# Cached attention of the sample tokens with stationary queries, reversed keys and a running scan

### Which function is being tuned?

```python
def stick_breaking(q, k, v, bias, q_start):
    z = jnp.einsum('bqhd,bkhd->bhqk', q, k) * d ** -0.5 + bias
    mask = k_pos[None, :] < q_pos[:, None]                # strictly causal
    log_beta = jax.nn.log_sigmoid(z)
    log_keep = jnp.where(mask, jax.nn.log_sigmoid(-z), 0.0)
    later = lax.cumsum(log_keep, axis=3, reverse=True) - log_keep
    w = jnp.where(mask, jnp.exp(log_beta + later), 0.0)   # needs the sum over all later keys
    return jnp.einsum('bhqk,bkhd->bqhd', w, v)

# sample tokens: k = cached pages through page_table, then the 8 new keys
k_past = cache_sb_k[ie][page_table].reshape(B, past_len, SB_HEADS, SB_HD)
```

### What was edited?

The sample's scores get the queries as the stationary operand (four pairs of heads, 32 rows each, in four column groups) and the key pages as 512 moving columns. Rows are then head and token, columns are keys; pages are stored with their keys reversed and gathered in reversed order, so the sum over later keys is a running scan along the row on VectorE. The weights are turned by eight transposes, and the outputs are 32-row products of 128 columns. The stages of this work are spread over steps 2 to 14; the `f` and `i` jobs move so that steps 1 to 10 hold one each. The level masks leave the constants' tile for one of their own, loaded by a second transfer. The `start` flags of some PSUM products are set on the first product of a bank only.

```diff
-    + [(t, NPRE - 1 - i) for t, i in zip("ffififififii", (0, 1, 0, 2, 1, 3, 2, 4, 3, 5, 4, 5))]
+    + [(t, NPRE - 1 - i) for t, i in zip("ffifififfiii", (0, 1, 0, 2, 1, 3, 2, 4, 5, 3, 4, 5))]
...
-        f_step, i_step = (-1, 0, 2, 4, 6, 8), (1, 3, 5, 7, 10, 11)
-        state_step = (3, 4, 6, 8, 11, 12)
+        f_step, i_step = (-1, 0, 2, 4, 6, 7), (1, 3, 5, 8, 9, 10)
+        state_step = (3, 4, 6, 9, 10, 11)
...
-                for j in range(NPG // 2 * part, NPG // 2 * (part + 1)):
+                bank = sample_bank(("scores", part)).rearrange("p (j t) -> p j t", t=PAGE)
+                for p in range(4):
+                    q = pe.matmul(bank[rows_of(p)], queries(p), pages[:, 4 * part:4 * part + 4, p * PAGE:(p + 1) * PAGE],
+                                  start=True, stop=True)
...
+            def turn_weights(part):
+                ring_free(("turned", part))
+                pe.wait_ge(s_wS, 1)
+                for i in range(4):
+                    j = 4 * part + i
+                    q = pe.transpose(sample_bank(("turned", part))[:, i * P:(i + 1) * P], zs[:, j * P:(j + 1) * P], cols(core, "ident"))
+                q.then_inc(s_wT, 1)
...
+            def sample_outputs():
+                bank = sample_bank(("sample", 0))
+                pe.wait_ge(s_wnTc, 1)
+                pe.wait_ge(s_wTc, 2)
+                pe.wait_ge(s_vp, 16 * NPG)
+                for p in range(4):
+                    pe.matmul(bank[rows_of(p), 0:P], wn_turned[:, rows_of(p)], core.VTS[0:TQ, p * P:(p + 1) * P], start=True, stop=False)
+                for j in range(NPG):
                     for p in range(4):
-                        q = pe.matmul(PS[:, SA, j * HQ + p * 2 * TQ:j * HQ + (p + 1) * 2 * TQ],
-                                      pages[:, j, p * PAGE:(p + 1) * PAGE], queries(p), start=True, stop=True)
+                        q = pe.matmul(bank[rows_of(p), 0:P], w_turned[:, j, rows_of(p)], pages[:, j, p * P:(p + 1) * P],
+                                      start=False, stop=(j == NPG - 1))
...
-            def sample_sums():
-                pe.wait_ge(s_spS, 3)
-                pe.wait_ge(s_ev, len(JOBS))
-                pe.matmul(PS[0:TQ, SB, 0:HQ], cols(core, "neg_incl")[0:TQ, 0:TQ], small(an[:, :, :]), start=True, stop=True)\
-                  .then_inc(s_accn, 1)
-                pe.matmul(PS[:, SA, :], cols(core, "neg_incl"), wide(as_[:, :, :]), start=True, stop=False)
-                pe.matmul(PS[:, SA, :], cols(core, "neg_ones"), wide(later_s[:, :, :]), start=False, stop=True).then_inc(s_accS, 1)
...
-                pe.matmul(PS[0:HQ, SA, :], small(wn[:, :, :]), core.VTS[0:TQ, :], start=True, stop=False)
-                for j in range(NPG):
-                    q = pe.matmul(PS[0:HQ, SA, :], as_[:, j, :], pages[:, j, :], start=False, stop=(j == NPG - 1))
...
-            beside[9] = ("sample", 0)
...
                 if m == 11:
-                    sample_new_scores()
+                    turn_new_weights()
                 if m == 13:
-                    sample_sums()
-                if m == 14:
                     inter_outputs()
...
+                if m == 2:
+                    sample_scores(0)
+                if m == 3:
+                    sample_scores(1)
...
+                if m == 4:
+                    sample_new_scores()
...
+                if m in (9, 10):
+                    turn_weights(m - 9)
+                if m == 11:
+                    sample_outputs()
+                if m == 13:
+                    sample_turn()
                 if m == 14:
-                    sample_outputs()
-                if m == 15:
                     output_sums()
-                    sample_turn()
...
+                if m == 7:
...
+                    mine.step(dve.tensor_tensor_scan(as_[:, :], cols(core, "ones")[:, 0:1].to_broadcast([P, NPG * PAGE]), as_[:, :],
+                                                     pn[:, TQ - 1:TQ], ALU.mult, ALU.add))
...
-            dve.wait_ge(s_oT, 1)
-            for h in range(SBH):
-                r, p = SBD * (h % 2), h // 2
-                dve.tensor_copy(core.M[r:r + SBD, 4 + p, PW:W], PS[r:r + SBD, SA, p * HQ + h * TQ:p * HQ + (h + 1) * TQ])
```

More of the change, by code:

```diff
@@ L64 @@
 _layout = [("ones", P), ("sel", QUAD), ("eps", 1), ("neg_key", NCH), ("key", NCH), ("neg_incl_old", P), ("neg_last", 1), ("ident", P),
[L65 to L66 removed]
+           ("neg_incl", P), ("neg_ones", P), ("mask_own", PW), ("mask_halo", PW), ("before", TQ), ("cnt", 4 * 16),
+           ("levels", LEVELS * PW), ("levels_s", 4 * TQ)]
 COL = {}
@@ L109, in constants @@
     put("mask_halo", r < CH - HALO + i)
-    put("before", r < np.arange(TQ)[None])
+    put("before", np.arange(TQ)[None] < r % TQ)
     put("sel", (r % QUAD) == np.arange(QUAD)[None])
@@ L341, in even_layer @@
         total = sb("total", [1, 2, HP, PW])
-        biasq = sb("sample_bias", [P, SBH, TQ])
         pages = sb("pages", [P, NPG, HALF])
[L344 to L347, removed]
+        zs, as_ = sb("sample_z", [P, NPG * PAGE]), sb("sample_soft", [P, NPG * PAGE])
+        zn, an, pn, wn = (sb(f"{n}_new", [P, TQ]) for n in ("z", "soft", "prefix", "w"))
+        wn_turned = sb("w_new_turned", [TQ, P])
+        q_rows = sb("sample_queries", [P, SBH // 2, QUAD])
         nk = sb("keys", [P, 3, HALF])
@@ L402, in even_layer @@
             "z_mm", "z_out", "abs_out", "exp_out", "soft_out", "softplus_out", "softplus_masked", "exponent_mm",
[L403 to L406, removed]
+            "w_out", "w_masked", "o_mm", "early_tiles_free", "o_kept"))
+        s_qr, s_zS, s_zbS, s_fs, s_fn, s_t, s_wS, s_wn, s_wnm, s_wT, s_wTc, s_wnT, s_wnTc, s_oS, s_ocS, s_oT = (
+            sem(f"sample_{n}") for n in ("queries", "z_mm", "z_out", "soft_out", "soft_new", "exponent", "w_out", "w_new",
+                                         "w_new_masked", "w_turned", "w_turned_out", "w_new_turned", "w_new_turned_out", "o_mm",
                                          "o_copied", "o_turned"))
@@ L435, in even_layer @@
         n_carried = lambda m: (NCH - 2) * (m // NCH) + min(order(m), NCH - 2)
+        bias_of_row = vec(core, "bias_of_row")
         masks = lambda m: cols(core, ("mask_own", "mask_halo")[order(m)]).unsqueeze(1).unsqueeze(1).to_broadcast([P, 2, HP, PW])
-        before = cols(core, "before")[0:TQ, :].unsqueeze(1).to_broadcast([TQ, SBH, TQ])
-        small = lambda ap: ap.rearrange("p h q -> p (h q)")
-        wide = lambda ap: ap.rearrange("p j c -> p (j c)")
-        f_step, i_step = (-1, 0, 2, 4, 6, 8), (1, 3, 5, 7, 10, 11)
-        state_step = (3, 4, 6, 8, 11, 12)
+        f_step, i_step = (-1, 0, 2, 4, 6, 7), (1, 3, 5, 8, 9, 10)
+        state_step = (3, 4, 6, 9, 10, 11)
         old = lambda i: NPRE - 1 - i
-        RING = (("f", 0), ("f", 1), ("sums", 0), ("i", 0), ("sums", 1), ("f", 2), ("i", 1), ("sums", 2), ("f", 3), ("i", 2), ("sums", 3),
-                ("f", 4), ("i", 3), ("sums", 4), ("f", 5), ("sample", 0), ("sums", 5), ("i", 4), ("i", 5))
+        RING = (("f", 0), ("f", 1), ("sums", 0), ("i", 0), ("sums", 1), ("f", 2), ("scores", 0), ("i", 1), ("scores", 1), ("sums", 2),
+                ("f", 3), ("scores", 2), ("i", 2), ("sums", 3), ("f", 4), ("f", 5), ("sums", 4), ("i", 3), ("sums", 5), ("i", 4),
+                ("turned", 0), ("i", 5), ("turned", 1), ("sample", 0))
         ring_bank = {use: r % 2 for r, use in enumerate(RING)}
@@ L537, in ring_free @@
                     pe.wait_ge(s_ke, i + 1)
-                elif t == "sample":
-                    pe.wait_ge(s_zbS, 1)
+                elif t == "scores":
+                    pe.wait_ge(s_zbS, i + 1)
+                elif t == "turned":
+                    pe.wait_ge(s_wTc, i + 1)
                 else:
@@ L717, in outputs @@
                         q = pe.matmul(PS[r:r + SBD, OUTS, p * PW:(p + 1) * PW], core.VT[:, j, h * SBD:(h + 1) * SBD],
-                                      zw[:, m % BUFS, b, p, :], start=starts(m), stop=end(m), skip_group_check=True)
+                                      zw[:, m % BUFS, b, p, :], start=starts(m) and p == 0, stop=end(m), skip_group_check=True)
                 q.then_inc(s_om, 1)
@@ L753, in output_sums @@
                 m.then_inc(s_ss, 1)
+            sample_bank = lambda use: PS[:, ring_bank[use], :]
+            rows_of = lambda p: slice(QUAD * p, QUAD * (p + 1))
+            queries = lambda p: q_rows[:, p, :]
             def sample_scores(part):
[L756 to L759, removed]
-                for j in range(NPG // 2 * part, NPG // 2 * (part + 1)):
-                    for p in range(4):
-                        q = pe.matmul(PS[:, SA, j * HQ + p * 2 * TQ:j * HQ + (p + 1) * 2 * TQ],
-                                      pages[:, j, p * PAGE:(p + 1) * PAGE], queries(p), start=True, stop=True)
+                ring_free(("scores", part))
+                pe.wait_ge(s_kp, 16 * NPG)
+                pe.wait_ge(s_qr, 1)
```

(107 more changed lines are left out.)

85 lines of the change are left out of this document (40 added, 45 removed).

### Where does the old version spend its time?

How to read it: one execution, slowest core, us unless ns; L and a number is a source line. 1 busy time by engine, 2 the same in 40 slices (tenths; PEclk the granted TensorE clock), 3 DMA queues, 4 the chain that set the end, 5 groups by cost and what they waited for, 6 DMA issues and landing times. The chain is left out here.

```text
span 847.0 us, 11086 instructions; the slowest of 8 cores (837.7 to 847.0 us)
## 1 busy us (share of the span) xinstructions
PE 785.4 (93%) x4646; PEld 590.3 (70%) x4646; DVE 276.9 (33%) x672; ACT 217.3 (26%) x493; POOL 31.8 (4%) x46
## 2 busy tenths in 40 slices
PE   3599999998999999999967799999998989999996
PEld 2175556664336645558533779999997987999996
DVE  2178403420000255544453451110114976211001
ACT  3055211110002544443332232220013226211000
POOL 0000000000003000000300000000000250000000
PEclk9599999999999999997889899999999999999999
DMA  8998677618567700000600599766666498999850
GB/s 259 319 306 301 197 246 241 207 53 261 199 244 219 259 1 0 1 1 1 199 1 12 174 317 334 258 227 222 249 224 212 188 66 278 327 335 329 279 186 27
DMA packets 19201, 164.23 MB, mean 194 GB/s; under 512 B 5576, under 2 KB 7368, under 8 KB 9680
## 3 DMA queue, kind: packets, MB, share of 16 engines
q1 hardware_dynamic: 16864, 158.88, 58.0%
q0 software_dynamic: 1280, 4.20, 1.7%
q10 hardware_dynamic: 1008, 0.44, 0.2%
HBM read 161.69 MB, written 1.82 MB: 193 GB/s over the span
## 5 line engine op out<-in xcount | busy, mean ns | idle before, releaser
L569 PE MATMUL PS<-weights,even_h_old 128*128 128x512 f32 x288 | 130.9, 600 | 0.0
L1515 PE MATMUL PS<-trunks_h,weights 128*128 128x166 f32 (+1 forms) x752 | 100.1, 293 | 0.0
L1515 PE MATMUL PS<-trunks_hidden,weights 128*128 128x166 f32 (+1 forms) x768 | 99.7, 291 | 0.0
L1515 PEld LDWEIGHTS PS<-trunks_hidden,weights 128*128 128x128 f32 x768 | 99.1, 190 | 0.0
L1515 PEld LDWEIGHTS PS<-trunks_h,weights 128*128 128x128 f32 x752 | 98.7, 190 | 0.0
L569 PEld LDWEIGHTS PS<-weights,even_h_old 128*128 128x128 f32 x288 | 53.4, 191 | 63.3 <-issue 61.7
L571 PE MATMUL PS<-even_h_new,weights 128*128 128x166 f32 (+1 forms) x320 | 59.3, 345 | 2.1 <-ACT even_h_new L872 2.1
L237 PE MATMUL PS<-weights,c_silu 128*24 128x512 f32 x352 | 47.3, 659 | 14.7 <-DMA weights<-in_ada 14.7
L571 PEld LDWEIGHTS PS<-even_h_new,weights 128*128 128x128 f32 x320 | 52.2, 193 | 10.5 <-issue 5.6
L1677 DVE TENSOR_TENSOR trunks_hidden<-trunks_hidden 128x166 f32<-128x166 f32 (+1 forms) x64 | 20.1, 316 | 106.7 <-ACT trunks_hidden L1579 106.7
L1573 ACT ACTIVATE trunks_terms<-PS 128x166 f32<-128x166 f32 (+1 forms) x32 | 9.5, 297 | 139.8 <-PE PS L1515 139.2
(11 more groups left out here) (295 smaller groups left out, 921.1 us busy)
## 6 DMA issues: line engine op xcount, KB each, us to landing
weights<-in_w SPq DMA_DIRECT2D x24, 2048.0 KB, 10.9
weights<-in_ada SPq DMA_DIRECT2D x22, 2048.0 KB, 10.6
weights<-in_even_in SPq DMA_DIRECT2D x9, 2048.0 KB, 12.0
trunks_weights_more<-in_w SPq DMA_DIRECT2D x8, 2048.0 KB, 9.6
weights<-in_even_out SPq DMA_DIRECT2D x2, 2048.0 KB, 10.5
trunks_weights_more<-in_ada SPq DMA_DIRECT2D x2, 2048.0 KB, 17.4
weights<-in_odd_in SPq DMA_DIRECT2D x2, 2048.0 KB, 9.7
weights<-in_odd_out SPq DMA_DIRECT2D x2, 2048.0 KB, 11.7
```

The costliest lines, as they stand in the source:

```text
L569: m = pe.matmul(bank, a(k), w[:, k * HALF:(k + 1) * HALF], start=(k == 0), stop=(k == KT - 1))
L1515: m = pe.matmul(PS[:, n % BANKS, 0:N], a, b, start=(k == 0), stop=(k == len(pairs) - 1))
```

### How long did it take before?

| what | before |
|---|---|
| three timed runs | 848.04, 872.65, 874.05 us |
| profiled execution, span of the slowest core | 847.0 us (837.7 to 847.0 us over the cores) |
| TensorE matmul busy | 785.4 us (93%) |
| VectorE busy | 276.9 us (33%) |
| ScalarE busy | 217.3 us (26%) |
| mean granted TensorE clock, core 6 | 0.964 |
| HBM traffic | 193 GB/s over the span |

### What happened to the run time?

The kernel now needs 2.5% less time.

The change made the kernel faster: ratio 0.9747 to the kernel before, 95% interval [0.9727, 0.9767], about 21.5 us. The median of all five runs is 865.82 us (before, five runs: 851.11 us), but in three of the five one die ran at a lower clock, and the ratio leaves such runs out on both sides, which keeps 827.22 and 828.26 us here.

The account below looks back on a forecast made before the run. The prediction took TensorE to bound the kernel where the change acts; 9 + 17.5 - 6.5, about 20 us off the 847 us span, gave 828 us as likeliest, with a range of 814 to 853 us.

Parts of the forecast that it names:

- TensorE bounds the loop: Where the change acts, TensorE was busy 89.10 of 89.23 us from 300.00 to 389.23, VectorE and ScalarE about half busy.
- The scores, 9 us off: Stretch from 389.23 to 402.67 us, mostly 64 score passes of 16 columns: 13.44 us shrink to about 4.5 us.
- The price of the wide form: Sixteen score passes of 512 columns in four column groups, at 0.134 us each, cost about 2.2 us.
- The end, 17.5 us off: Last stretch before the trunk: outputs move beside an earlier step, sums leave TensorE; 44.63 us become about 27 us.
- The transposes and small outputs cost 6.5 us: About 90 passes now in TensorE's busy part, from 0.105 us each with some overlap by column groups, charged 6.5 us.
- VectorE and ScalarE charged nothing: The 1,024-wide scan and activations fall on engines with half their time free, so they add no time.
- The rival: Last steps: small outputs keep the clock low, wide vector work delays the carry; about 848 us (within 2%: chance 0.21).

### Why the time came out as predicted, and where the steps missed

The main cause of the gain is the form of three groups of products, and less their place in the loop. The new forms took the sample's scores on TensorE from 10.65 to 2.12 us, its outputs from 9.85 to 2.37 us, and the 4.4 us of triangular sums off it altogether. The lengths before hold a share of the lower clock, at which part of those products ran: at the full clock the scores would be 7.28 us (two halves of 3.64), and the outputs in their old form took 8.25 us when they were put at the new step. Before the change, the two halves of the scores on core 7, then the sums and the first output product on core 6:

```profile
387.46 3.64 PE L762 MATMUL PS<-q_of_head,even_pages 128*128 128x16 f32 x32
392.76 7.01 PE L762 MATMUL PS<-q_of_head,even_pages 128*128 128x16 f32 x32
```

```profile
436.18 0.38 PE L777 MATMUL PS<-even_soft_new,const 8*8 8x64 f32 x2 [4.30 <-DVE even_sample_later L1326]
436.49 2.08 PE L779 MATMUL PS<-even_sample_soft,const 128*128 128x512 f32 x2
438.36 1.91 PE L780 MATMUL PS<-even_sample_later,const 128*128 128x512 f32 x2
...
449.56 1.07 PE L786 MATMUL PS<-v_sample,even_w_new 8*64 8x512 f32 x2 [1.81 <-DVE even_w_new L1341]
```

Undone one at a time; the attention is the stretch from the first exponent product to the first product of the trunk:

- With the sample's output products back to 512 columns for each page, left at their new step, the kernel took 0.9833 of the time before instead of 0.9747, and the attention 161.4 us instead of 154.2.
- With the cached scores back to 16 columns for each key page, at their new steps and without the layout that the later stages need, it took 0.9799, and the attention 161.3 us.
- Without the triangular sums and the vector chain that feeds them, the kernel before took 0.9953, and its attention 175.2 us instead of 177.8.
- With the new forms but the sample's chain behind the scores back in the late steps, it took 0.9767 [0.9732, 0.9801], and the attention 157.6 us.

By the attention's length that is 7.2 + 7.1 + 2.6 + 3.4, 20.3 of the 23.6 us. The rest, 3.3 us, was not isolated; the order of the `f` and `i` jobs, the place of the scores and interactions between the parts are in it, and the terms need not add exactly.

The prediction point by point:

**TensorE bounds the loop, so work taken off it comes off the time.** Right. Sixteen wide passes put back at step 11 lengthened that step by 5.8 us, their whole extra length.

**The scores, 9 us off (13.44 to 4.5 us for the stretch of step 9 that held them).** Right in mechanism and slightly large for what the form is worth: with the narrow form put back the attention grew by 7.1 us, and with three quarters of the narrow scores left out of the kernel before it shrank by 8.2 us. The price of the wide form from lines with column groups (2.2 us) met the measured 2.12 us. The Trainium skill, "TensorEngine Tiling (Array Packing)", section "When to Use Tiling", advises this swap where the moving side is 64 columns or fewer; the trace agrees, 3.64 us became 1.06 us for four pages. Beside the narrow products stand their weight loads, before the change 32 of them busy for 3.81 us beside 3.64 us of products, 0.119 us each; that the loads set the pace is likely, and was not tried by itself. By the Trainium skill, "TensorE: Matmul & The Clock Gate", section "LDWEIGHTS (loading the stationary operand)", a load takes its time by the columns loaded, which for 128 of them comes to an estimated 107 ns; the trace is near that.

**The end, 17.5 us off (from 44.63 us, between the exponent product of step 12 and the trunk, to about 27 us), because the outputs leave it and the sums leave TensorE.** The size was nearly met, 24.88 us on the same core, 19.75 us off. Here is the step that was half right: it put the gain of the outputs down to where they stand. Back in its late steps, with its new forms, the chain left this stretch at 32.6 us (medians of the cores), of 44.6 before and 24.0 after. So 12.0 us went from it with the chain about where it had been, and the place took the other 8.6 us. But most of these were paid elsewhere: the kernel lost only about 2 us of time by the late place (the intervals of 0.9767 and 0.9747 overlap) and 3.4 us of the attention, because the steps before shrank by what had moved out of them. What the place did give by itself shows in TensorE's wait before the trunk, 6.80 us before, 6.07 us with the chain late, and 2.60 to 3.40 us after the change.

**The transposes and small outputs cost 6.5 us in the busy part.** Too large. The eight transposes took 2 x 0.60 us and the 72 output passes 0.42 + 1.95 us, 3.6 us in all. The charge started from 0.105 us a pass, the mean of a stretch in which most passes load 128 columns of weights; passes that load 32 and move 128 in four column groups took 1.95 us for 64, 0.030 us each.

**VectorE and ScalarE charged nothing.** Nearly right. The scan took 2.33 us and no step waited for it, but TensorE waited 0.75 us in step 6 for an eviction behind the 1,024-wide activations. For the scan, the Trainium skill, "DVE: opcode table, instruction layouts, handler registers and perf-mode slots", section "Datapath and trigger behaviour", says that the built-in scan runs at half throughput; the trace agrees, an addition of the same 128x1024 took 1.21 us (L1352).

**The rival, a clock that the small outputs keep low through the last steps, with the carry delayed, 848 us.** It did not come. From 389.89 to 420.26 us, with all the transposes and the small outputs in it, core 6 had a granted clock of 1.00. It fell later, to 0.84 from 420.26 us to the trunk, and cost little: the attention took 154.1 us there and 153.1 us on cores 5 and 7, which kept 1.00 from 420 to 446 us.

So 9 + 17.5 - 6.5 came to 20 us where 21.5 was measured (and 23.6 us by the attention). The three terms were off one against another: some 2 us too much for the scores, some 2 us too little for the end, and some 3 us too much charged for the small products. That the forecast of 828 us came so close is in part luck, and the term for the end stands on a reason that was half right.

### What carries over to other kernels?

Where a few query columns meet many keys, make the queries stationary, put the groups of heads side by side in column groups, and move 512 columns of keys; price both forms by lines of the same shape in the trace, and price passes with small weight loads apart from those that load 128 columns. When a change alters form and place at once, put back one of them before giving either the credit: in a loop whose busy steps are full, work moved out of the end is paid where it goes. TensorE's clock can fall in a step with only short products, on some cores and not on others, so look at the granted clock of every step and of every core, before and after.

### What did the runs show of the hardware?

- The granted clock fell though the record had TensorE busy: in the kernel before it was 0.65 from 389.23 to 402.67 us with 13.44 of 13.44 us busy. There 32 passes of 16 columns took 3.64 us at one level (2.4 GHz) and the next 32 took 7.0 us, mostly at the other (1.2 GHz). On cores 2 and 5 of the same execution the second 32 took 3.91 and 3.75 us. The Trainium skill, "TensorE: Matmul & The Clock Gate", section "What's actually happening", has the gate follow how busy the array has been; by the record alone this stretch does not look idle, so the busy share of a profile is not what to judge by.
- With the cached scores back at 16 columns for each key page, two groups of 32 passes between job halves in the new steps, three cores of eight kept the full clock and five did not, in one execution. The same code had its clock cost on some cores only.
- After the change VectorE stood still 6.8 us on cores 1 and 3 in step 4, and 4.9 and 4.2 us on cores 0 and 2, with "remote" as what ended it, while the value pages were being gathered; the cores of the other die show no such wait. It is not new with the change: before, where the gather stood later, it took 5.4, 5.1 and 6.3 us on cores 4, 5 and 7. In the runs with the sample's chain back in the late steps, or with its outputs back at 512 columns, it fell on cores 4 to 7, for 4.9 to 8.0 us. Core 1 after the change, whose operands had been ready since 345.2 us:

```profile
344.41 0.81 PE L693 MATMUL PS<-q_of_head,k_T 64*128 64x158 f32 x8
...
349.38 0.82 DVE L1239 TENSOR_TENSOR even_z_then_w<-PS,sb_bias 128x632 f32<-128x632 f32 x1 [6.82 <-remote]
...
351.69 0.25 PE L775 MATMUL PS<-k_T,even_sample_queries 128*32 128x8 f32 x8 [2.84 <-DVE even_keys L1301]
```

It made step 4 about 3 us longer on core 1 than on the undisturbed cores (13.7 us against 10.8), and cores 1 and 3 are the two slowest of that execution (825.4 and 824.1 us). The prediction has no term for it. What it waited for was not tried.
